# Rows of an expert job fetched by token from DRAM and transposed, in place of a product with a selection matrix

## The diff under test

The first job is gathered as before. ScalarE, right after the high part of the second token block is made, also stores the normed rows (1 MB in two transfers) to a DRAM tensor. For every later job the selection matrix is made one unit earlier by VectorE; TensorE multiplies it with a column of token numbers (two matmuls of one column), which gives the token number of each slot; VectorE copies that to an integer tile; GpSimd, in a new loop, issues an indirect DMA that fetches the 128 rows (512 KB) into SBUF; and at the place of the old gather TensorE waits for them and transposes eight tiles of 128 x 128 float32. A slot without a token gets token 0's row; the result of such a slot is not read. ScalarE and VectorE apply the factor 1/LIFT when they make the high and low parts, since the selection matrix no longer does. GpSimd makes the token numbers among the constants ahead of the experts.

```diff
@@ -92,6 +92,7 @@
     DENSE_U = DENSE_UNITS
     SLOTS = 3
 
+    rows_normed = nc.dram_tensor("rows_normed", [NB * P, D], F32, kind="Internal").ap()
     rows_kept = nc.dram_tensor("rows_kept", [JOBS * P, D], F32, kind="Internal").ap()
 
     ctx = ExitStack()
@@ -196,6 +197,9 @@
         limit = over("limit", [P, 1], F32)
         row, early, row_gate = (over(name, [P, TOP_K, NB], F32) for name in ("row", "early", "row_gate"))
         row_i = over("row_i", [P, TOP_K, NB], I32)
+        job_rows = back[:, 0, 0, :]
+        tokens, tokens_h = over("tokens", [P, NB], F32), over("tokens_h", [P, NB], F16)
+        slot_tokens = over("slot_tokens", [P, 1], I32)
         ident_h = over("ident_h", [P, P], F16)
         before_h, ones_h = over("before_h", [P, P], F16), over("ones_h", [P, P], F16)
         pick = over("pick", [P, NB, E], F16)
@@ -338,6 +342,11 @@
         zeros_made = sem("zeros_made")
         zeros_stored = sem("zeros_stored")
         first_places_read = sem("first_places_read")
+        normed_stored = sem("normed_stored")
+        slot_tokens_summed = sem("slot_tokens_summed")
+        slot_tokens_ready = sem("slot_tokens_ready")
+        job_gather_begun = sem("job_gather_begun")
+        job_rows_in = sem("job_rows_in")
         y_evicted = sem("y_evicted")
         y_stored = sem("y_stored")
         all_y_stored = sem("all_y_stored")
@@ -689,6 +698,9 @@
                     pool.tensor_copy(before_h[:], before)
                     pool.memset(ones_h[:], 1.0)
                     pool.tensor_copy(ident_h[:], ident[:])
+                    step(pool.iota(tokens[:], pattern=[[P, NB]], base=0, channel_multiplier=1,
+                                   allow_small_or_imprecise_dtypes=True))
+                    pool.tensor_scalar(tokens_h[:], tokens[:], LIFT, None, ALU.mult)
                     pool.iota(slot, pattern=[[1, P]], base=1, channel_multiplier=0,
                               allow_small_or_imprecise_dtypes=True).then_inc(constants_made, 1)
                 rms(2 * l + 1, LIFT if l else 1.0)
@@ -758,6 +770,13 @@
             step(pool.tensor_tensor(row[:], row[:], early[:], ALU.mult))
             pool.tensor_copy(row_i[:], row[:]).then_inc(rows_wanted, 1)
             pool.wait_ge(rows_wanted, 1)
+            pool.wait_ge(normed_stored, 16 * NB)
+            last = pool.value_load(jobs[0:1, 0:1], min_val=E - 1, max_val=E - 1 + MORE)
+            with pool.Fori(0, last) as i:
+                pool.wait_ge(slot_tokens_ready, i + 1)
+                pool.sem_inc(job_gather_begun, 1)
+                pool.indirect_dma_start(job_rows, None, rows_normed[:, :],
+                                        bass.IndirectOffsetOnAxis(ap=slot_tokens[:, 0:1], axis=0)).then_inc(job_rows_in, 16)
             pool.wait_ge(all_y_stored, 1)
             for k in range(TOP_K):
                 for b in range(NB):
@@ -987,6 +1006,8 @@
             act.wait_ge(gap_ready, 1)
             act.activation(tw[:, 0, :], dif[:], ACT.Tanh, scale=0.5 / LIFT).then_inc(top_weight_steps, 1)
             high_rows(1)
+            for b in range(NB):
+                act.dma_start(rows_normed[b * P:(b + 1) * P, :], xn[:, b, :]).then_inc(normed_stored, 16)
             act.activation(idle[:], mhalf[:, 0:1], ACT.Silu)
 
             def unit_ops(j):
@@ -998,7 +1019,7 @@
                 act.wait_ge(gather_done, j + 1)
                 for k in range(2):
                     act.activation(act_hi[:, 4 * k:4 * k + 4, 0:P], bank[k][:].rearrange("p (k n) -> p k n", k=4),
-                                   ACT.Copy).then_inc(gathered_hi_made, 1)
+                                   ACT.Copy, scale=1.0 if isinstance(j, int) else 1.0 / LIFT).then_inc(gathered_hi_made, 1)
 
             def outputs(i):
 
@@ -1396,8 +1417,10 @@
 
                 for k in range(2):
                     dve.wait_ge(gathered_hi_made, 2 * j + k + 1)
-                    dve.tensor_tensor(act_lo[:, 4 * k:4 * k + 4, 0:P], bank[k][:].rearrange("p (k n) -> p k n", k=4),
-                                      act_hi[:, 4 * k:4 * k + 4, 0:P].bitcast(F32), ALU.subtract).then_inc(gathered_lo_made, 1)
+                    dve.scalar_tensor_tensor(out=act_lo[:, 4 * k:4 * k + 4, 0:P], in0=bank[k][:].rearrange("p (k n) -> p k n", k=4),
+                                             scalar=1.0 if isinstance(j, int) else 1.0 / LIFT,
+                                             in1=act_hi[:, 4 * k:4 * k + 4, 0:P].bitcast(F32),
+                                             op0=ALU.mult, op1=ALU.subtract).then_inc(gathered_lo_made, 1)
 
             def last_outputs():
 
@@ -1427,8 +1450,11 @@
                 def between(s):
                     if not more:
                         earlier_rows(s)
+                    elif s == 3:
+                        matrix(i + 1)
                     elif s == 4:
-                        matrix(i + 1)
+                        dve.wait_ge(slot_tokens_summed, i + 1)
+                        dve.tensor_copy(slot_tokens[:], bank[0][:, 0:1]).then_inc(slot_tokens_ready, 1)
 
                 job_rest(vec_unit_ops(dve, DENSE_U + UNITS * i), lambda c: lo(EXPERT0, c, i=i),
                          between, lambda: gathered(i + 1) if more else None,
@@ -1880,6 +1906,20 @@
                                             skip_group_check=True)
                 ins.then_inc(gather_done, 1)
 
+            def list_tokens(j):
+
+                pe.wait_ge(selection_ready, j + 1)
+                for b in range(NB):
+                    ins = pe.matmul(bank[0][:, 0:1], sel[:, b, :], tokens_h[:, b:b + 1], start=(b == 0), stop=(b == NB - 1))
+                ins.then_inc(slot_tokens_summed, 1)
+
+            def gather_rows(j):
+
+                pe.wait_ge(job_rows_in, j * 16)
+                for kt in range(KT):
+                    ins = pe.transpose(bank[kt // 4][:, (kt % 4) * P:(kt % 4 + 1) * P], job_rows[:, kt * P:(kt + 1) * P], ident[:])
+                ins.then_inc(gather_done, 1)
+
             def scatter_last():
 
                 pe.wait_ge(scatter_matrix_ready, 1)
@@ -1905,12 +1945,14 @@
                         for b in range(NB):
                             ins = pe.matmul(bank[0][:, b * P:(b + 1) * P], sel[:, b, :], ident_h[:], start=True, stop=True)
                         ins.then_inc(selection_turned, 1)
+                    if s == 4 and more:
+                        list_tokens(i + 1)
                     turn(s - 1)
                     if s == 2:
                         pe.wait_ge(y_evicted, 2 * i + 1)
                     down(s - 2)
                 if more:
-                    gather(i + 1)
+                    gather_rows(i + 1)
                 turn(UNITS - 1)
                 down(UNITS - 2)
                 down(UNITS - 1)
```

## What the kernel has to compute

```python
def swiglu(t, wg, wu, wd):
    return (jax.nn.silu(t @ wg) * (t @ wu)) @ wd

def moe_swiglu(h, router_w, wg, wu, wd):
    t = h.reshape(B * S, D)                      # 256 x 1024, the normed rows
    logits = (t @ router_w).astype(jnp.float32)
    top_v, top_i = lax.top_k(logits, TOP_K)      # TOP_K = 2
    top_w = jax.nn.softmax(top_v, axis=-1)
    gates = jnp.sum(jax.nn.one_hot(top_i, N_EXPERTS) * top_w[..., None], axis=1)
    out = jnp.zeros((B * S, D), jnp.float32)
    for e in range(N_EXPERTS):                   # wg, wu: 1024 x 1792, wd: 1792 x 1024
        out = out + gates[:, e:e + 1] * swiglu(t, wg[e], wu[e], wd[e])
    return out

# in the second layer
h2 = rmsnorm(x, norm_ffn[1])
x = x + moe_swiglu(h2, router_w[0], expert_w_gate[0], expert_w_up[0], expert_w_down[0])
```

## The kernel as it stood

| what | value |
|---|---|
| median of three runs (lowest, highest) | 904.81 us (904.34, 904.83) |
| the profiled execution: its time; its span | 902.8 us; 901.0 us |
| TensorE matmul busy | 867.4 us (96%) |
| VectorE / ScalarE / GpSimd busy | 694.5 (77%) / 579.2 (64%) / 102.1 us (11%) |
| mean granted clock of TensorE, share of full speed | 0.992 |
| the chain that ended last: TensorE's share | 84% |
| 445 to 500 us and each 60 us from 500 to 800 us: TensorE busy, granted clock | all of it, 1.00 |
| the same stretches: data moved | 362 to 369 GB/s |
| 848 to 854 us: data moved | 391 GB/s |
| product with the selection matrix (L1878) | 256 matmuls, from 394.1 to 822.0 us |
| store of a job's result (L1012), from issue to landing | 5.3 / 5.8 / 6.1 us (min / median / max), 512 KB each |

### Its profile

The page is one execution under the profiler, slowest core; times in us unless marked ns, Lnnn a source line. Parts: engine busy times, 40 slices in busy tenths (PEclk is TensorE's granted clock), DMA queues, the critical chain, the costliest instruction groups (busy, mean ns, idle before and its releaser), DMA issues.

```text
span 901.0 us, 12922 instructions
## 1 busy us (share of the span) xinstructions
PE 867.4 (96%) x4434; PEld 729.2 (81%) x4434; DVE 694.5 (77%) x759; ACT 579.2 (64%) x645; POOL 102.1 (11%) x142
## 2 busy tenths in 40 slices
PE   6997999999999998989999999999999999999995
PEld 6986888888887996778888888888888888888884
DVE  5886665545545696778988989889888898898896
ACT  6558563443444549467777777777777777777772
POOL 2233010000000406239100000000000000000301
PEclk9999999999999999989999999999999999999999
DMA  9608485555553443429999999999999999999981
GB/s 322 246 1 290 142 287 201 182 187 203 174 177 131 160 163 95 161 95 342 365 355 367 365 360 377 357 369 376 364 367 369 369 373 361 374 376 359 378 320 47
DMA packets 176815, 245.68 MB, mean 273 GB/s; under 512 B 10134, under 2 KB 149500, under 8 KB 176780
## 3 DMA queue, kind: packets, MB, share of 16 engines
q1 hardware_dynamic: 174156, 236.23, 76.7%
q0 software_dynamic: 1472, 5.28, 1.7%
q10 hardware_dynamic: 1152, 3.71, 1.1%
HBM read 238.37 MB, written 6.82 MB: 272 GB/s over the span
## 4 chain that ended last, share of the span: by engine, by line
PE 84%; DVE 5%; ACT 4%; issue 2%; DMA 2%; POOL 2%; SPq 1%; POOLq 0%; DVEq 0%; ACTq 0%
PE bank L1483 26%; PE bank L1485 26%; PE bank L1484 25%; DVE w_lo L1058 2%; PE bank L1878 2%; PE bank L1548 1%; DMA back<-rows_kept,row_i 1%; ACT pr L914 1%; DMA raw<-in_w_in 1%; POOL back L764 1%; PE bank L1506 1%; PE bank L1574 0%; ACT w_hi L781 0%; ACT tr L893 0%; PE bank L1707 0%
## 5 line engine op out<-in xcount | busy, mean ns | idle before, releaser
L1058 DVE TENSOR_TENSOR w_lo<-raw,w_hi 128x2048 fp32r<-128x2048 f32 (+3 forms) x224 | 508.6, 2279 | 109.6 <-ACT w_hi L781 109.4
L781 ACT ACTIVATE w_hi<-raw 128x2048 fp32r<-128x2048 f32 (+3 forms) x224 | 425.1, 1902 | 95.6 <-PE bank L1485 95.3
L1483 PE MATMUL bank<-w_hi,act_lo 128*128 128x512 f32 (+1 forms) x720 | 283.7, 394 | 10.5 <-DVE act_lo L1253 5.9
L1485 PE MATMUL bank<-w_hi,act_hi 128*128 128x512 f32 (+1 forms) x720 | 280.4, 390 | 0.0
L1484 PE MATMUL bank<-w_lo,act_hi 128*128 128x512 f32 (+1 forms) x720 | 279.6, 388 | 0.0
L1483 PEld LDWEIGHTS bank<-w_hi,act_lo 128*128 128x128 f32 x720 | 135.7, 188 | 40.6 <-issue 11.8
L1485 PEld LDWEIGHTS bank<-w_hi,act_hi 128*128 128x128 f32 x720 | 135.6, 188 | 27.5
L1484 PEld LDWEIGHTS bank<-w_lo,act_hi 128*128 128x128 f32 x720 | 135.9, 189 | 25.7
L1483 PE MATMUL bank<-w_hi,sm_lo 128*128 128x512 f32 (+1 forms) x336 | 135.7, 404 | 0.2 <-DVE sm_lo L545 0.2
L1485 PE MATMUL bank<-w_hi,sm_hi 128*128 128x512 f32 (+1 forms) x336 | 130.8, 389 | 0.0
L1484 PE MATMUL bank<-w_lo,sm_hi 128*128 128x512 f32 (+1 forms) x336 | 129.9, 387 | 0.0
(11 more groups left out here) (250 smaller groups left out, 775.7 us busy)
## 6 DMA issues: line engine op xcount, KB each, us to landing
raw<-in_expert_w_gate SPq DMA_DIRECT2D x112, 512.0 KB, 6.4
raw<-in_expert_w_up SPq DMA_DIRECT2D x112, 512.0 KB, 8.8
raw<-in_expert_w_down SPq DMA_DIRECT2D x112, 512.0 KB, 6.7
raw<-in_dense_w_gate SPq DMA_DIRECT2D x22, 512.0 KB, 3.7
raw<-in_dense_w_up SPq DMA_DIRECT2D x22, 512.0 KB, 5.0
raw<-in_dense_w_down SPq DMA_DIRECT2D x22, 512.0 KB, 4.4
raw<-in_w_in SPq DMA_DIRECT2D x16, 512.0 KB, 5.5
raw<-in_w_out SPq DMA_DIRECT2D x16, 512.0 KB, 4.5
```

Of the source, the lines that this page charges most:

```text
L781: act.activation(w_hi[:, split_slot(first, c), 0:width], raw[:, raw_slot(first, c), 0:width], ACT.Copy).then_inc(hi_made, 1)
L1058: dve.tensor_tensor(w_lo[:, s, 0:width], raw[:, raw_slot(first, c), 0:width], w_hi[:, s, 0:width].bitcast(F32), ALU.subtract).then_inc(lo_ ...
L1483: pe.matmul(o, a_l, b_h, start=start, stop=False, **k)
L1485: return pe.matmul(o, a_h, b_h, start=False, stop=stop, **k)
```

## On the chip

Change in run time: +0.9%.

| | before | after |
|---|---|---|
| median of six runs (lowest, highest) | 904.3 us (902.2, 904.83) | 912.61 us (908.77, 913.31) |
| profiled execution: its time; its span | 902.8; 901.0 us | 913.31; 911.5 us |
| TensorE busy | 867.4 us | 865.7 us |
| data moved in the whole run | 245.68 MB | 250.40 MB |

The ratio is 1.009, with a 95% interval of 1.0073 to 1.0108: about 8 us slower, where 4.5 us faster was forecast. The time lies outside the range.

A forecast was written before the change was run, and what follows sets the result against it. The prediction took TensorE to bound the expert jobs: 1.80 us of gather less 0.92 for transposes and 0.21 for listing and changing over saves about 0.65 us per job, 4.5 in seven, giving 900.3 us (8 in 10: 898.5 to 905.0).

The forecast's parts named there:

- Eight transposes cost 0.92 us, listing the tokens and changing over 0.21: TensorE's gather, seven of eight replaced: 1.80 us less 0.92 and 0.21 leaves about 0.65 us per job, 4.5 in seven.
- Whatever TensorE sheds per job shortens the job: Expert jobs: TensorE is busy all 60 us and the chain runs through it alone, so its savings count in full.
- The load queue waits for VectorE to free a buffer: Weight loads in expert jobs: the queue waits for VectorE, not the other way about.
- the 381 that the forecast pace needed: Memory traffic: with 0.5 MB more per job, 369 GB/s would have to become about 381.
- The other side: Memory queues near their limit, chunks or fetched rows late: 910 us; slower by over 0.2% had chance 0.13.
- the price of 1.4 us per job: TensorE's wait per job for 0.5 MB if the queues are near their limit; 0.75 us net, times seven.
- The fetched rows in time: Rows wanted about 19.9 us after the token list; copy, descriptors and an 8.9 us landing fit, several us to spare.
- GpSimd, the copy and the stores free: Off the chain: GpSimd idle, VectorE's copy fits its idle time (52.56 of 60 us busy), ScalarE's stores fall in waits.

## Review

### Why the prediction was wrong

The main cause of the slower time is the added memory traffic. The weight stream of the expert jobs already ran at 362 to 369 GB/s before, which is close to all that it reaches in any run here (367 to 373 GB/s over 60 us where the loads are behind), and the change adds 512 KB per job and 1 MB once. With the same change but a fetch of 32 bytes per token (the 1 MB store kept) the kernel took 903.9 us (before: 903.64 us); with the kernel before plus only the traffic it took 909.96 us, and with two fetches per job 919.39 us. The change itself took 912.61 us.

- **Eight transposes cost 0.92 us, listing the tokens and changing over 0.21, so TensorE sheds about 0.65 us per job.** Right for the transposes: they took 0.87 us in place of 1.80. The rest was put too high: the two small matmuls and the two transposes behind them took 0.31 us (556.58 to 556.89), 0.08 us more than such a pair of transposes alone (0.23), so TensorE shed some 0.9 us. With the wait described next taken away, and a fetch of 32 bytes per token, a job took 60.4 us against 61.4.
- **Whatever TensorE sheds per job shortens the job.** Wrong, and it sank the gain. TensorE busy for 60 of 60 us does not mean that nothing else is as long: a chain beside it, from ScalarE's next weight chunk through VectorE's two low parts in a row to the low part of the last hidden block (`sm_lo`), ended at nearly the same moment as TensorE's own work. With 0.93 us shed from the gather TensorE waits 0.88 us at the last down product in six of the seven jobs and 1.67 us in the seventh (where a weight chunk also landed late), so the slack was at most some 0.05 us, and from the gather to that product it is 4.91 us in both kernels. Shortening the gather of the kernel before by 16 of its 32 matmuls, about 0.9 us, left the time at 903.54 us and put a wait of 0.80 us at the same product.
- **The load queue waits for VectorE to free a buffer, so the loads are not the limit.** Wrong as a proof of room, and this is the step that turned the sign. Those waits (21 to 29 us in 60) showed that the buffers were full, a lead that can be used up once, while the transfers themselves went on at up to 369 GB/s, with the DMA engines as busy (share 1.07 to 1.08) as in the runs in which the loads fell behind. In the change the waits shrink to 9.4, 3.3, 3.6, 1.1 and 0.6 us per stretch and then vanish, at a rate that stays at 368 to 370 GB/s in place of the 381 that the forecast pace needed.
- **The other side: the queues are near their limit, weight chunks land late, 910 us.** It named the right mechanism and nearly the time, but was given 0.13; the price of 1.4 us per job was right in size (the second fetch of a job cost 9.4 us in seven jobs, 1.34 us each), yet it is not paid job by job. The first jobs live on the lead; the bill comes in the last job, where four fetches of 512 KB meet a stream with no lead. A half chunk (512 KB) took 17.03 us to land, TensorE stood 1.46 and 3.38 us, and then ran 5.8 us at half its clock, which cost 2.8 us more. Of the 10.5 us between the two profiled spans, 7.6 lie behind the last result copied in the loop.
- **The fetched rows in time; GpSimd, the copy and the stores free.** Right: TensorE has no idle time before its transposes of the fetched rows. In the last one, the descriptors were begun at 805.25 us and the rows used at 822.41, 17.2 us later, against a median landing of 9.6 us. A plain transfer in place of the indirect one gave 910.6 us against 909.96, so the kind of transfer and its 2 to 3 us on GpSimd show no cost.

The page "HBM Reference" of the Trainium skill, section "Specifications (TRN2)", says that a core streaming alone goes well above its per-core share of about 358 GB/s, to about 425. By that figure 381 GB/s would have had room. The trace does not agree for this stream: one core, with weights, stores and fetches together, stood at 367 to 373 GB/s over every full stretch of 60 us in which the loads were behind, and the measurement decides.

Even with a fetch of 32 bytes per token and the wait for VectorE gone the kernel took 901.94 us, ratio 0.9987 (0.997 to 1.0005), some 2 us under the kernel before, which is not clear of noise, where the shorter jobs alone would give about 7: they ask for weights faster, the lead goes, and 6 us come back in the last job. So TensorE, the chain over VectorE and the weight stream all ended within about 2% of one another.

Open: between the changed kernel (912.61 us) and the kernel before with the same traffic (909.96 us) some 2 us remain. Their intervals against the kernel before overlap (1.0073 to 1.0108, 1.0043 to 1.0094), so part of it may be noise. It wasn't taken apart, and the start of the expert part varied by as much (the first result was copied between 458.5 and 462.8 us over these kernels).

### What to carry to other kernels

Before paying for less work on the busiest engine with bytes, compare the rate of the stretch with the rate that the stream reaches when it is behind, and don't go by its buffer waits: a queue that waits for buffers can still be within 1% of its limit, and the loss shows first where the lead runs out, far from the change. To see whether a saving on a full engine counts, look at the next thing that this engine waits for and how long its other input has been ready: here that slack was under 0.1 us, for a saving of 0.9. A cheap test of both is one kernel with the work and no bytes, and one with the bytes and no work.

### What the runs showed of the hardware

- One core's transfers, with weight rows of 1 KB (gate and up) and 4 KB (down) and fetched rows of 4 KB together, levelled off at 367 to 373 GB/s over 60 us; a second fetch per job left it there and cost 9.4 us.
- Indirect and plain fetches of 128 rows of 4 KB cost the same within the noise beside a full stream: 909.96 and 910.6 us.
- Eight float32 transposes of 128 x 128 follow each other in 0.87 us, and 32 float16 matmuls of 128 x 128 in 1.80 us.
- After stalls of 1.46 and 3.38 us on TensorE, 3.0 us of matmuls between them, the granted clock was 0.50 for 5.8 us, with matmuls 0.43 us apart in place of 0.23: that cost 2.8 us more.
